# Who subtracts the high halves of the weights: VectorE alone instead of VectorE and GpSimd

### Which function is being tuned?

```python
def expert_block(args):
    xb, e = args                                   # 128 rows of tokens sent to expert e
    gu = xb @ w_gate_up[e] + b_gate_up[e]          # (128, 1024) @ (1024, 2048)
    gate, up = jnp.split(gu, 2, axis=-1)
    gate = jnp.minimum(gate, SWIGLU_LIMIT)
    up = jnp.clip(up, -SWIGLU_LIMIT, SWIGLU_LIMIT)
    glu = gate * jax.nn.sigmoid(SWIGLU_ALPHA * gate)
    return ((up + 1.0) * glu) @ w_down[e] + b_down[e]   # (128, 1024) @ (1024, 1024)
```

### Which lines change?

VectorE subtracts all 2048 columns of every chunk (all 1696 of the two narrow ones), and GpSimd subtracts nothing. The semaphore `lo_pool` is gone, and with it the waits of SyncE and TensorE for it. `block_of`, which gave the width of a chunk and VectorE's share, becomes `width_of`.

```diff
-DVE_COLS = 1664
...
-def block_of(n):
-
-    return (4 * SMALL, 1408) if n < 2 else (CHUNK, DVE_COLS)
+def width_of(n):
+
+    return 4 * SMALL if n < 2 else CHUNK
...
                 if free is not None:
                     sp.wait_ge(lo_dve, free)
-                    sp.wait_ge(lo_pool, free)
...
                 if free:
                     sp.wait_ge(lo_dve, n0 + (k - free + 1))
-                    sp.wait_ge(lo_pool, n0 + (k - free + 1))
...
             def low_ready(n):
                 pe.wait_ge(lo_dve, n + 1)
-                pe.wait_ge(lo_pool, n + 1)
...
             def low(n):
 
                 dve.wait_ge(hi_done, n + 1)
-                w = block_of(n)[1]
+                w = width_of(n)
...
             def low_x(n0, k):
                 dve.wait_ge(hi_done, n0 + (k + 1))
-                Vv.tensor_tensor(wlo[:, k % SPL, 0:DVE_COLS], xraw(k)[:, 0:DVE_COLS], whi[:, k % SPL, 0:DVE_COLS],
-                                 ALU.subtract).then_inc(lo_dve, 1)
+                Vv.tensor_tensor(wlo[:, k % SPL, :], xraw(k), whi[:, k % SPL, :], ALU.subtract).then_inc(lo_dve, 1)
...
-            def low_x(n0, k):
-                pool.wait_ge(hi_done, n0 + (k + 1))
-                G.tensor_tensor(wlo[:, k % SPL, DVE_COLS:], xraw(k)[:, DVE_COLS:], whi[:, k % SPL, DVE_COLS:],
-                                ALU.subtract).then_inc(lo_pool, 1)
...
                 with pool.Fori(1, NE) as e:
-                    E, X, D, ne = E0 + e, X0 + e, D0 + e, n0 + e * EC
-                    for c in range(2, EC + 2):
-                        low_x(ne, N0 + GUC - EC + c)
-                        if c == 11:
-                            gather(D + 2, X + 2)
+                    E, X, D = E0 + e, X0 + e, D0 + e
+                    gather(D + 2, X + 2)
                     scatter(E - 1, e - 1)
```

More of the change, by code:

```diff
@@ L229, in layer @@
         h2_d = nc.dram_tensor("h2_rows", (SEQ, DM), F32).ap()
-        names = """hi_done lo_dve lo_pool split_used vec_in par_in pos_in wq_in wr_in bias_in gn_in xr_in h2_out
+        names = """hi_done lo_dve split_used vec_in par_in pos_in wq_in wr_in bias_in gn_in xr_in h2_out
             acc_out out_done konst_ok pad_ok iota_ok tg_ok vec_tr vec_ok xsq xs_ok x_tr hT_hi_ok hT_lo_ok lat_sq
@@ L1475, in _ @@
             G.memset(U[:, :, 0:3], 0.0).then_inc(pad_ok, 1)
-            def low(n):
-                pool.wait_ge(hi_done, n + 1)
-                w, d = block_of(n)
-                G.tensor_tensor(wlo[:, n % SPL, d:w], raw[:, n % RAW, d:w], whi[:, n % SPL, d:w], ALU.subtract).then_inc(lo_pool, 1)
             def inv_rms(c, n, width):
@@ L1490, in _ @@
                 inv_rms(j, 1, DM).then_inc(x_rms, 1)
-            for n in range(5):
-                low(n)
             pool.wait_ge(lat_sq, 2 * NT)
@@ L1495, in _ @@
             inv_rms(8, 4, KVR).then_inc(lat_rms, 1)
-            for n in range(5, 11):
-                low(n)
             by_head = lambda t: t.rearrange("p (h d) -> p h d", h=HEADS)
@@ L1549, in _ @@
             ins.then_inc(tg_ok, 1)
-            def low_x(n0, k):
-                pool.wait_ge(hi_done, n0 + (k + 1))
-                G.tensor_tensor(wlo[:, k % SPL, DVE_COLS:], xraw(k)[:, DVE_COLS:], whi[:, k % SPL, DVE_COLS:],
-                                ALU.subtract).then_inc(lo_pool, 1)
-            def presplit(n0):
-                low_x(n0, N0)
-                low_x(n0, N0 + 1)
-            low(11)
-            presplit(0)
             for j in range(NT):
@@ L1588, in one_pass @@
             def one_pass(r):
-                E0, X0, D0, n0 = r * NE, r * (NE + 1), r * PADE, r * PASS
+                E0, X0, D0 = r * NE, r * (NE + 1), r * PADE
                 gather(D0, X0)
                 gather(D0 + 1, X0 + 1)
-                for c in range(2, GUC + 2):
-                    low_x(n0, N0 + c)
                 gather(D0 + 2, X0 + 2)
                 with pool.Fori(1, NE) as e:
-                    E, X, D, ne = E0 + e, X0 + e, D0 + e, n0 + e * EC
-                    for c in range(2, EC + 2):
-                        low_x(ne, N0 + GUC - EC + c)
-                        if c == 11:
-                            gather(D + 2, X + 2)
+                    E, X, D = E0 + e, X0 + e, D0 + e
+                    gather(D + 2, X + 2)
                     scatter(E - 1, e - 1)
-                low_x(n0, N0 + PASS - 2)
-                low_x(n0, N0 + PASS - 1)
                 scatter(E0 + (NE - 1), NE - 1)
@@ L1607, in _ @@
             one_pass(0)
-            more_passes(pool, lambda r: (presplit(r * PASS), one_pass(r)))
+            more_passes(pool, one_pass)
             pool.sem_inc(all_added, 1)
```

3 lines of the change are left out of this document (1 added, 2 removed).

### Where does the old version spend its time?

One profiled execution on the slowest core, in us unless ns is written; L12 is line 12 of the kernel. 1 busy time (PEld: TensorE's weight loads), 2 busy tenths in 40 slices (PEclk: granted clock), 3 DMA queues, 4 the chain that ended last, 5 costly groups with the idle time before them and its releaser, 6 DMA issues.

```text
span 1669.1 us, 22226 instructions
## 1 busy us (share of the span) xinstructions
PE 1480.9 (89%) x6727; PEld 1199.1 (72%) x6727; DVE 1358.4 (81%) x1216; ACT 1008.6 (60%) x934; POOL 906.1 (54%) x562
## 2 busy tenths in 40 slices
PE   6998998699999999999999999999999999999983
PEld 6864687577777777777777777777777777777772
DVE  5566545488999888999888899988899988899982
ACT  5437543376666666666666666666666666666662
POOL 3200351476555776655776655577655577655573
PEclk9999997899999999999999999999999999999996
DMA  9211035478888888888888888888888888888874
GB/s 268 102 49 51 1 120 214 165 282 326 325 322 319 317 321 326 326 324 316 317 326 324 325 323 318 319 318 326 318 321 321 319 323 321 321 321 323 312 263 127
DMA packets 103003, 457.41 MB, mean 274 GB/s; under 512 B 22407, under 2 KB 23486, under 8 KB 70142
## 3 DMA queue, kind: packets, MB, share of 16 engines
q1 hardware_dynamic: 92270, 427.41, 67.0%
q0 software_dynamic: 10704, 29.64, 8.0%
HBM read 442.85 MB, written 23.59 MB: 279 GB/s over the span
## 4 chain that ended last, share of the span: by engine, by line
PE 52%; DVE 21%; issue 16%; ACT 8%; DMA 1%; DVEq 0%; ACTq 0%; POOL 0%; SPq 0%; POOLq 0%
PE ps L724 21%; PE ps L727 10%; DVE wlo L1270 9%; ACT whi L976 7%; PE ps L456 5%; DVE uc L1380 4%; PE ps L762 3%; PE ps L611 3%; PE ps L711 2%; DVE XT_lo L1362 2%; DVE uc L1385 2%; DVE gc L1372 1%; PE ps L510 1%; PE ps L481 1%; PE ps L669 1%
## 5 line engine op out<-in xcount | busy, mean ns | idle before, releaser
L1552 POOL TENSOR_TENSOR wlo<-raw,whi 128x384 fp32r<-128x384 f32 x256 | 476.8, 1870 | 273.2 <-ACT whi L976 270.3
L1270 DVE TENSOR_TENSOR wlo<-raw,whi 128x1664 fp32r<-128x1664 f32 x256 | 529.7, 2090 | 74.0 <-ACT whi L976 73.7
L976 ACT ACTIVATE whi<-raw 128x2048 fp32r<-128x2048 f32 x256 | 486.6, 1913 | 135.5 <-PE ps L727 128.3
L1270 DVE TENSOR_TENSOR wlo<-raw_more,whi 128x1664 fp32r<-128x1664 f32 x128 | 281.6, 2208 | 67.9 <-ACT whi L976 67.8
L1552 POOL TENSOR_TENSOR wlo<-raw_more,whi 128x384 fp32r<-128x384 f32 x128 | 274.8, 2154 | 51.9 <-ACT whi L976 51.6
L976 ACT ACTIVATE whi<-raw_more 128x2048 fp32r<-128x2048 f32 x128 | 245.6, 1919 | 78.9 <-PE ps L727 74.9
L724 PE MATMUL ps<-whi,XT_hi 128*128 128x512 f32 x1024 | 287.0, 403 | 1.0 <-issue 1.0
L724 PE MATMUL ps<-whi,XT_lo 128*128 128x512 f32 x1024 | 274.9, 390 | 0.0
L727 PE MATMUL ps<-wlo,XT_hi 128*128 128x512 f32 x1024 | 274.1, 389 | 0.0
L724 PEld LDWEIGHTS ps<-whi,XT_hi 128*128 128x128 f32 x1024 | 199.0, 197 | 43.7 <-issue 1.4
L724 PEld LDWEIGHTS ps<-whi,XT_lo 128*128 128x128 f32 x1024 | 193.6, 189 | 41.6
(11 more groups left out here) (288 smaller groups left out, 1788.6 us busy)
## 6 DMA issues: line engine op xcount, KB each, us to landing
raw<-in_w_gate_up_dram SPq DMA_DIRECT2D x192, 1024.0 KB, 6.1
raw_more<-in_w_gate_up_dram SPq DMA_DIRECT2D x64, 1024.0 KB, 6.4
raw_more<-in_w_down_dram SPq DMA_DIRECT2D x64, 1024.0 KB, 7.0
raw<-in_w_down_dram SPq DMA_DIRECT2D x64, 1024.0 KB, 6.8
raw<-in_w_in_dram SPq DMA_DIRECT2D x6, 1024.0 KB, 10.5
raw<-in_w_out_dram SPq DMA_DIRECT2D x4, 1024.0 KB, 4.9
xnat<-in_x_dram SPq DMA_DIRECT2D x4, 512.0 KB, 5.3
x<-in_x_dram POOLq DMA_DIRECT2D x4, 512.0 KB, 5.6
```

The lines of the kernel that those rows point to most:

```text
L976: S.activation(whi[:, k % SPL, :], xraw(k), ACT.Copy).then_inc(hi_done, 1)
L1270: Vv.tensor_tensor(wlo[:, k % SPL, 0:DVE_COLS], xraw(k)[:, 0:DVE_COLS], whi[:, k % SPL, 0:DVE_COLS], ALU.subtract).then_inc(lo_dve, 1)
L1552: G.tensor_tensor(wlo[:, k % SPL, DVE_COLS:], xraw(k)[:, DVE_COLS:], whi[:, k % SPL, DVE_COLS:], ALU.subtract).then_inc(lo_pool, 1)
```

### What were the times without the change?

| what | us |
|---|---|
| median of 3 runs | 1673.26 |
| lowest, highest run | 1668.55, 1675.0 |
| span of the profiled execution | 1669.1 |
| busy: TensorE matmuls | 1480.9 (89%) |
| busy: VectorE | 1358.4 (81%) |
| busy: ScalarE | 1008.6 (60%) |
| busy: GpSimd | 906.1 (54%) |
| bytes moved by DMA | 457.41 MB, mean 274 GB/s |

### What was expected?

TensorE's 3.34 us wait per expert for VectorE's uc, delayed by GpSimd, was taken as the bound. 41.52 - 2.07 - 1.0 = 38.45 us, times 31 experts, +0.3 ahead: -94.9 us, so 1578.4 us; range 1555 to 1622.

### Did it help?

Change in run time: -6.4%.

The changed kernel takes **1563.63 us** (median of 4 runs, 1561.83 to 1564.23) against 1672.15 (4 runs, 1668.55 to 1675.0) for the one before on the same chip: a ratio of 0.936, 95% interval 0.933 to 0.938. Forecast were 1578.4 us and a range of 1555 to 1622. The sign and the mechanism were right.

What follows compares the result with a forecast made beforehand.

Steps and rivals of the forecast that it cites:

- The wider subtraction: VectorE's subtraction of each chunk, 1664 to 2048 columns: 0.40 us longer, 2.295 us.
- VectorE's load: VectorE's busy time per expert once GpSimd's subtractions go: from 37.2 to 35.4 us.
- The chain to `uc`: VectorE's path to the product uc that TensorE's transposes await: -2.07 us per expert, the wait falling to about 1.3.
- The last down chunk: TensorE's wait for the low part of each expert's last down chunk: nothing gained or lost, 0.1 us either way.
- the covers: Time in hand before TensorE needs the other chunks' low parts: 0.9 us for the third, 0.8 for the fourth, cost 0.
- The clock: TensorE's half clock behind the wait for uc: -1.0 us per expert taken, bounds 0 and -1.5.
- the mirror case of 1563 us: The clock never falls behind the experts: 37.95 us an expert, 1563 us; counted with the forecast, chance 0.56.
- SyncE's missing wait: SyncE's loads wait for one semaphore instead of two: 0 to 0.5 us earlier, not on the path, 0.
- Ahead of the experts: Twelve subtractions before the expert loop: +1.1 us on the chain, -0.8 at the first expert, net +0.3.
- that of the clock (1609): Rival: the clock still falls behind every expert, 39.45 us an expert, 1609 us; chance 0.24.
- that of the transfers (1609 to 1625): Rival: chunk transfers come late or VectorE's time in hand runs out, 1609 to 1625 us; chance 0.10.
- The slower one (1699): Rival: VectorE's instructions don't return to their short durations, 0.80 us more per expert, 1699 us; chance 0.06.

Runs made afterwards that it cites:

- the two ghost kernels: Changed kernel plus one unneeded GpSimd instruction per expert chunk: a subtraction reading SBUF, 1809.1 us; a fill that reads nothing, 1559.16 us.
- e5_alone_two: Kernel before, with VectorE alone subtracting each expert's first two gate and up chunks, the other ten still split: 1614.43 us, ratio 0.966.
- e6_alone_three: Kernel before, with VectorE alone subtracting each expert's first two gate and up chunks and the last down chunk: 1602.89 us, ratio 0.960.
- e1_experts_only: Changed kernel, but the 12 chunks ahead of the experts stay split between VectorE and GpSimd as before: 1555.64 us, ratio 0.931.
- the two comparisons of whole kernels: Changed kernel against the change in the experts alone (1555.64 us); VectorE alone only ahead of the experts against the kernel before (1677.62 us, ratio 1.0034).
- the wide delay: Changed kernel plus one VectorE instruction of 1792 columns ahead of the two products that write uc: 1666.18 us, ratio 0.996.

### Why was the prediction right, and where it was off?

1. *The wider subtraction.* 2.295 us forecast, 2.286 and 2.291 measured. Right.
2. *VectorE's load.* 35.4 us per expert forecast, 35.27 measured; `onehot` and both pairs came back to 0.69, 1.29 and 1.29. Right, and the cause is shown by the two ghost kernels.
3. *The chain to `uc`.* -2.07 us forecast, -2.02 measured (3.34 to 1.32). Right in each term: each subtraction 0.40 longer, the pairs 0.82 and 2.03 shorter.
4. *The last down chunk*, 5. *the covers.* Nothing forecast. No wait for a low part is in the trace, and the third low part is ready at 881.54 for matmuls that start at 883.00: 1.5 us of cover instead of 0.9, since at full clock everything behind the transposes is earlier for ScalarE too. Right. The last down chunk has 0.27 us of cover (ready at 871.18, wanted at 871.45). In `e5_alone_two` and `e6_alone_three` these covers were what ran out.
6. *The clock.* **This is the term that was mis-sized.** Taken were -1.0, the clock falling for one expert in three; it never fell. And what came back was 1.89 us an expert (38.18 less 36.29), where 1.5 was the bound. Of that, 1.64 is the clock in an ordinary period (6.20 to 4.60 us up to the second chunk, where 1.5 was worked out). Another 0.25 on the mean comes from ten longer periods that the prediction had not looked at: five of 42.17 us, with two stretches at half clock in a row (TensorE works 5.4 us at half clock instead of 3.4), and five of 41.95, whose work is no longer than in the ordinary ones but where TensorE waits 0.68 us for GpSimd's low part of the last down chunk. The waits of the kernel before, 380 to 1500 us, have four of them:

```profile
PE ps L751 <- POOL wlo L1552: 2.7, 4, 0.7
```

So the clock's term is about -1.8 where -1.0 was taken, and -0.1 is this wait, which step 4 had put at nothing. Together 31 x 0.89 = 27.6 us more than forecast. The one row that spoke for a clock that stays up was attention's 1.48 us in the earlier trace rows, and it pointed the right way. It didn't settle the matter: behind the very same wait the clock fell in two of twelve profiles, and in `e6_alone_three` it fell behind 1.4 us with 0.2 ahead of it. One expert in three was neither. That the mirror case of 1563 us hit the time is luck: it gains 7.8 us less in the loop than was measured, and outside it 9.0 us more were lost than forecast.
7. *SyncE's missing wait.* 0 forecast, "not on the path". In the loop that is right. At the first expert it is wrong: the ninth chunk's load starts beside the first gather, which everything waits for, and that costs 2.4 us of the gather. The step asked only whether an earlier load helps, and not what it collides with.
8. *Ahead of the experts.* +0.3 forecast with bounds of 0 and 4.8; +7.5 in the profile, outside the bounds. Both terms that the step named are there: about 1.2 us of wider subtractions in the chain (0.4 at each of two waits in attention, 0.4 around 258 us), and -0.84 at the first `uc`. What it left out are the clock (1.7 us in each of two places, 3.4) and the gather (2.4). The rest is 1.1 us that are there by 42 us, where two profiles of the changed kernel differ by 3.0 themselves, and 0.3 around 270.

The sum: 38.45 us an expert forecast and 37.70 measured, a difference of 0.75: 0.89 from step 6, of which the chain takes back 0.05 and the first period, at 40.2 us longer than the others, 0.08. That makes -118.5 where -95.2 stood. With +7.5 where +0.3 stood and +1.8 behind the loop, -109.2 us of span, against -94.9 forecast. (By the medians of the runs it is -108.5.)

Of the rivals, that of the clock (1609), that of the transfers (1609 to 1625) and that of no effect (1673) didn't come about. DMA's share of 0.95, where 0.94 was worked out, with 1.9 us in hand suggests that the second was not far off. The slower one (1699) has its mechanism excluded, since the durations are back. The sign named for the forecast, half clock behind about ten of 31 experts, didn't come either: there were none.

**The better version.** `e1_experts_only` (1555.64 us) is faster than both kernels: the change in the loop, where it gives 118 us, and not ahead of it, where it cost 8.0 and 5.7 us in the two comparisons of whole kernels.

### What carries over to other kernels?

If two engines share a piece of work to save time and the instructions of one have two sizes of duration in the trace, add up what the sharing costs the busier engine: here GpSimd took 4.8 us per expert off VectorE (12 x 0.40) and held it up for 6.6 (12 x 0.24 in the subtractions, 0.8 in `onehot`, 0.83 and 2.04 in the two pairs). Taking away only the part that stands in the way may not be enough, since the rest can become the bound once the wait is gone: two of twelve chunks gave half of the gain here, three six tenths. An edit of 0.4 us in front of TensorE can cost 2.1 where the clock then falls behind the wait it lengthens, so each wait of TensorE on a changed path has to be looked at for its own length, in the small stages ahead of the loop too.

### What did the runs show of the hardware?

- GpSimd's fills of 128 x 1024 elements, 12 per expert, changed no VectorE duration: 2.29 us with them and without. Its subtraction of two SBUF inputs of 384 columns lengthened VectorE's by 0.81 us where VectorE's came second, on unrelated data; where GpSimd's came second it took 3.04 us instead of 0.9, and VectorE's kept its 2.29.
- TensorE's granted clock stayed at 2.4 GHz behind single waits of 1.3 and 1.8 us between two dense stretches, for all experts. Behind waits of 3.3 it fell to 1.2 for every expert, with the wide delay and in the kernel before. Behind a pair of waits 2.6 us apart it fell sometimes: 0.2 and 1.4 us, 7 of 22; 0.8 and 1.3 us, 11 of 20.
- In attention, where TensorE's work is thinner, the outcome changed from execution to execution: behind a wait of 1.48 us the clock fell in two of twelve profiles, behind a later one in none of five at 1.45 us and in five of seven at 1.85.
- A fall cost 1.46 us behind the delay and 1.7 in attention.
- An indirect gather of 128 x 1024 elements took 5.5 us to land with 52 GB/s moving in all, and 7.9 beside a plain load of 1 MB, with 169.
